# Delta rule: 64x64 products of neighbouring heads in opposite halves of the partitions, a 96-column product cut into 64 and 32, and a weight split moved behind the last level

### What is the reference?

```python
def gdn_mixer(xn, w_in, conv_w, a_log, dt_bias, o_gain, w_out):
    ...
    decay = jnp.where(causal, jnp.exp(jnp.where(causal, diff, 0.0)), 0.0)
    kb = kc * bc[..., None]
    vb = vc * bc[..., None]
    tri = jnp.where(strict, jnp.einsum('bhnld,bhnmd->bhnlm', kb, kc) * decay, 0.0) + jnp.eye(L, dtype=f32)
    u = lax.linalg.triangular_solve(tri, vb, left_side=True, lower=True)
    w = lax.linalg.triangular_solve(tri, kb * jnp.exp(gc)[..., None], left_side=True, lower=True)
    qk = jnp.einsum('bhnld,bhnmd->bhnlm', qc, kc) * decay
    ...
    def step(state, inp):
        uu, ww, qkk, qd, kd, dec = inp
        v_new = uu - jnp.einsum('bhld,bhdv->bhlv', ww, state)
        o = jnp.einsum('bhld,bhdv->bhlv', qd, state) + jnp.einsum('bhlm,bhmv->bhlv', qkk, v_new)
        state = state * dec[..., None, None] + jnp.einsum('bhld,bhlv->bhdv', kd, v_new)
        return state, o
    ...
    return (o * jax.nn.silu(z)) @ w_out
```

### What does the change do?

The change does four things. `ax6` and `xax6` write the 64x64 product of an even head to partitions 0 to 63 and that of an odd head to partitions 64 to 127, through the new function `sides`. Their evictions `x6` and `level6` become two each, one for even and one for odd heads, and the semaphores behind them count to two per tile. `xax5` does its product with 96 stationary columns as one with 64 and one with 32. VectorE's split of the third weight chunk (`split.dve(dve, 3)`) stands behind `level6` instead of before it.

```diff
--- before.py
+++ after.py
@@ -3692,25 +3692,35 @@
             pe.wait_ge(sem("g_up4"), 4 * q + 4)
             each_half(q, lambda h: split(2 + 2 * q, h), lambda th, h: am[:, th, :], lambda th, h: odd(up[:, th, :]), "ax5")
 
+        def sides(q, bank, lhs, right, done):
+
+            for h in range(VH):
+                side = slice(64 * (h % 2), 64 * (h % 2) + 64)
+                r = nc.tensor.matmul(ps[side, bank, 64 * h:64 * h + 64], lhs(VH * q + h), right(h), start=True, stop=True)
+            r.then_inc(sem("g_" + done), 1)
+
         def xax5(q):
             pe.wait_ge(sem("g_x5"), q + 1)
             pe.wait_ge(sem("g_low"), q + 1)
             x = mm.x[q]
-            each(q, lambda h: ps[0:96, 3 + 2 * q, 64 * h:64 * h + 64], lambda th, h: low[:, th, :], lambda th, h: x[:, h, :], "up5_mm")
+            for h in range(VH):
+                for b in (0, 64):
+                    n = 64 - b // 2
+                    r = nc.tensor.matmul(ps[b:b + n, 3 + 2 * q, 64 * h:64 * h + 64], low[:, VH * q + h, b:b + n], x[:, h, :], start=True, stop=True)
+            r.then_inc(sem("g_up5_mm"), 1)
             each(q, lambda h: ps[0:32, 2 + 2 * q, 32 * h:32 * h + 32], lambda th, h: x[:, h, 0:32], lambda th, h: low[:, th, 0:32], "low5_mm")
 
         def ax6(q):
             pe.wait_ge(sem("g_up5"), 2 * q + 2)
-            each(q, lambda h: ps[0:64, 3 + 2 * q, 64 * h:64 * h + 64], lambda th, h: am[64:P, th, 0:64], lambda th, h: up[64:P, th, 64:P], "ax6")
+            sides(q, 3 + 2 * q, lambda th: am[64:P, th, 0:64], lambda h: up[64:P, VH * q + h, 64:P], "ax6")
 
         def xax6(q):
-            pe.wait_ge(sem("g_x6"), q + 1)
+            pe.wait_ge(sem("g_x6"), 2 * q + 2)
             pe.wait_ge(sem("g_low5"), q + 1)
-            x = mm.x[q]
-            each(q, lambda h: ps[0:64, 2 + 2 * q, 64 * h:64 * h + 64], lambda th, h: low[0:64, th, 0:64], lambda th, h: x[0:64, h, :], "up6_mm")
+            sides(q, 2 + 2 * q, lambda th: low[0:64, th, 0:64], lambda h: mm.x[q][0:64, h, :], "up6_mm")
 
         def new_values(t, bank):
-            pe.wait_ge(sem("g_up6"), t + 1)
+            pe.wait_ge(sem("g_up6"), 2 * t + 2)
             if t == 0:
                 pe.wait_ge(sem("g_bv"), 1)
             for c in range(2):
@@ -3784,7 +3794,7 @@
         xax6(1)
         new_values(0, 6)
         next_state(0)
-        pe.wait_ge(sem("g_up6"), 2)
+        pe.wait_ge(sem("g_up6"), 4)
         from_state(2, QH, "ks_mm")
         read(0, 4)
         pe.wait_ge(sem("g_state"), 2)
@@ -3854,7 +3864,8 @@
         def x6(q):
             act.wait_ge(sem("g_ax6"), q + 1)
             act.wait_ge(sem("g_low5_mm"), q + 1)
-            copy(mm.x[q][0:64, :, :], heads8(3 + 2 * q)[0:64, :, :]).then_inc(sem("g_x6"), 1)
+            for i in range(2):
+                copy(mm.x[q][0:64, i:VH:2, :], heads8(3 + 2 * q)[64 * i:64 * i + 64, i:VH:2, :]).then_inc(sem("g_x6"), 1)
 
         def values(t, bank):
             for c in range(2):
@@ -3952,7 +3963,8 @@
 
         def level6(q):
             dve.wait_ge(sem("g_up6_mm"), q + 1)
-            v.tensor_copy(up[0:64, VH * q:VH * q + VH, 64:P], heads8(2 + 2 * q)[0:64, :, :]).then_inc(sem("g_up6"), 1)
+            for i in range(2):
+                v.tensor_copy(up[0:64, VH * q + i:VH * q + VH:2, 64:P], heads8(2 + 2 * q)[64 * i:64 * i + 64, i:VH:2, :]).then_inc(sem("g_up6"), 1)
 
         def root(t):
             dve.wait_ge(sem("g_sq"), 2 * t + 2)
@@ -3977,9 +3989,9 @@
         split.dve(dve, 2)
         level5(0)
         level5(1)
-        split.dve(dve, 3)
         level6(0)
         level6(1)
+        split.dve(dve, 3)
         dve.wait_ge(sem("g_bv"), 2)
         for c in range(2):
             dve.wait_ge(sem("g_ks_mm"), c + 1)
```

### Where does the old version spend its time?

The page is one execution under the profiler, slowest core; times in us unless marked ns, Lnnn a source line. Parts: engine busy times, 40 slices in busy tenths (PEclk is TensorE's granted clock), DMA queues, the critical chain, the costliest instruction groups (busy, mean ns, idle before and its releaser), DMA issues. The chain is left out here.

```text
span 1405.2 us, 19630 instructions
## 1 busy us (share of the span) xinstructions
PE 1320.7 (94%) x7848; PEld 1074.9 (76%) x7848; DVE 906.8 (65%) x1255; ACT 672.0 (48%) x968; POOL 218.3 (16%) x123
## 2 busy tenths in 40 slices
PE   6998889999999989899999989989999989989998
PEld 2784558678888786677888868978887878868987
DVE  1687895778778667668665474655455587554664
ACT  2544343264443355555443345655563767436561
POOL 0001551131000040304000001200001342500300
PEclk9999998999999989999999999999999999999999
DMA  8861560539889664367675449715543531038840
GB/s 313 308 205 49 179 242 2 194 128 319 282 298 310 219 193 169 132 202 232 225 241 182 148 117 207 223 50 158 186 143 107 184 133 61 32 101 169 213 148 30
DMA packets 160635, 247.24 MB, mean 176 GB/s; under 512 B 15064, under 2 KB 100028, under 8 KB 160032
## 3 DMA queue, kind: packets, MB, share of 16 engines
q1 hardware_dynamic: 159216, 239.61, 53.7%
q0 software_dynamic: 1328, 6.38, 1.2%
HBM read 244.86 MB, written 4.24 MB: 177 GB/s over the span
## 5 line engine op out<-in xcount | busy, mean ns | idle before, releaser
L199 DVE TENSOR_TENSOR w_lo<-w_raw,w_hi 128x2048 fp32r<-128x2048 f32 (+3 forms) x176 | 402.6, 2295 | 240.0 <-ACT w_hi L190 239.9
L217 PE MATMUL ps<-w_hi,act_hi 128*128 128x512 f32 (+4 forms) x1216 | 472.6, 389 | 16.1 <-DVE act_lo L877 6.4
L219 PE MATMUL ps<-w_hi,act_lo 128*128 128x512 f32 (+4 forms) x1216 | 462.8, 381 | 0.0
L218 PE MATMUL ps<-w_lo,act_hi 128*128 128x512 f32 (+4 forms) x1216 | 462.5, 380 | 0.0
L190 ACT CAST w_hi<-w_raw 128x2048 fp32r<-128x2048 f32 (+3 forms) x176 | 316.8, 1806 | 248.3 <-PE ps L219 206.9
L217 PEld LDWEIGHTS ps<-w_hi,act_hi 128*128 128x128 f32 x1216 | 230.8, 190 | 62.3 <-issue 15.6
L219 PEld LDWEIGHTS ps<-w_hi,act_lo 128*128 128x128 f32 x1216 | 230.3, 189 | 37.2
L218 PEld LDWEIGHTS ps<-w_lo,act_hi 128*128 128x128 f32 x1216 | 230.8, 190 | 34.4 <-issue 1.0
L684 POOL TENSOR_TENSOR nstat<-nstat,con 128x1 f32<-128x1 f32 x8 | 5.4, 680 | 416.9 <-DVE nstat L679 416.9
L217 PE MATMUL ps<-w_hi,ffn_gh 128*128 128x512 f32 x176 | 69.7, 396 | 0.0
L219 PE MATMUL ps<-w_hi,ffn_gl 128*128 128x512 f32 x176 | 68.6, 390 | 0.0
(11 more groups left out here) (516 smaller groups left out, 1734.2 us busy)
## 6 DMA issues: line engine op xcount, KB each, us to landing
w_raw<-in_ffn_w_in SPq DMA_DIRECT2D x88, 512.0 KB, 4.8
w_raw<-in_fox_w_in SPq DMA_DIRECT2D x32, 912.0 KB, 8.3
w_raw<-in_ada_w SPq DMA_DIRECT2D x28, 1024.0 KB, 5.9
w_raw<-in_ffn_w_out SPq DMA_DIRECT2D x20, 1024.0 KB, 5.4
w_raw<-in_rwkv_w_rkv SPq DMA_DIRECT2D x12, 1024.0 KB, 7.0
con<-in_ada_w SPq DMA_DIRECT2D x48, 256.0 KB, 5.2
w_raw<-in_gla_w_in SPq DMA_DIRECT2D x10, 896.0 KB, 4.7
w_raw<-in_gdn_w_in SPq DMA_DIRECT2D x10, 896.0 KB, 4.9
```

The lines of the kernel that those rows point to most:

```text
L199: self.nc.vector.tensor_tensor(lo[:, s, 0:c["nk"], 0:c["width"]], self.raw[:, c["slot"], 0:c["nk"], 0:c["width"]], hi[:, s, 0:c["nk"], 0:c ...
L217: nc.tensor.matmul(out(t)[:, 0:w], xh[:, k, tok], hi[:, s, j, 0:w], start=start, stop=False)
L218: nc.tensor.matmul(out(t)[:, 0:w], xh[:, k, tok], lo[:, s, j, 0:w], start=False, stop=False)
L219: return nc.tensor.matmul(out(t)[:, 0:w], xl[:, k, tok], hi[:, s, j, 0:w], start=False, stop=stop)
```

### How fast was the old version?

| | |
|---|---|
| three timed runs | 1404.78, 1406.06, 1406.11 us; median 1406.06 |
| the profiled execution | 1406.89 us; its span 1405.2 us |
| granted TensorE clock over the span | 0.981 |
| TensorE (PE) busy | 1320.7 us, 94% |
| VectorE (DVE) busy | 906.8 us, 65% |
| ScalarE (ACT) busy | 672.0 us, 48% |
| GpSimd (POOL) busy | 218.3 us, 16% |
| 1206 to 1212 us: PE busy | 6.00 of 6.00 us |
| 1212 to 1220 us: PE busy | 7.87 of 8.00 us |
| 1220 to 1235 us: PE busy | 11.54 of 15.00 us |

### Faster or slower?

Run time stayed within half a per cent, up by 0.38%.

The changed kernel took 1411.85 us at the median of 22 runs, against 1406.22 us for the kernel before in 22 runs. The ratio is 1.0038, with a 95% interval from 1.0026 to 1.0050: slower by 3.7 to 7.0 us, 5.3 us at the ratio itself. The forecast was 1404.2 us, from 1402.6 to 1405.8.

A forecast was written before the change was run, and what follows sets the result against it. It took TensorE as nearly the only bound up to the last 64x64 product, then VectorE's eviction. 1.0 + 0.9 + 0.5 + 0.4 - 0.4 - 0.5 = 1.9 us gave 1404.2 us, from 1402.6 to 1405.8.

The forecast's parts named there:

- the 96-column products, once cut, would take 1.0 us less over the two tiles: Level 5: each tile's 64 and 32 columns take about 1.05 us instead of 1.57, so 1.0 us over two tiles.
- 64x64 products in opposite halves: Level 6: 32 passes in 1.01 us instead of 1.94; 0.9 us from the first product, 0.5 us from the second.
- the earlier eviction: Level 6: VectorE, no longer in the weight chunk's split when the second product ends, evicts some 0.4 us earlier.
- two-part evictions: One eviction becomes two: ScalarE 0.77 us a tile against 0.58, VectorE some 0.85 against 0.66; 0.4 us added.
- waits: TensorE waits for ScalarE instead of working through the other tile: about 0.5 us added.
- The split behind level 6: VectorE's third split has free time behind the sixth level; moving it there saves some 0.4 us of lateness.
- The granted clock: Shorter bursts could lower the clock inside the delta rule: ten microseconds at half clock, about 1409 us; slower overall given 0.04.
- All behind would slide along: Behind the change, the same chain of products and evictions should slide with it; one delta rule layer, so once.

### Why was the prediction wrong?

The main cause of the measured loss is the 96-column product (`xax5`, in level 5 of the inverse) cut into 64 and 32 head by head. TensorE pays for every change between a 64-column and a 32-column product, and there are 15 in each of the two tiles. With nothing but this cut, the kernel before took 4.29 us more over levels 5 and 6, from the first `xax5` product to the new values (12.55 instead of 8.26), and was slower by 0.26% (0.06% to 0.46%); with the cut undone, the changed kernel was faster than before by 0.24% (0.06% to 0.42%).

- **The failed step: the 96-column products, once cut, would take 1.0 us less over the two tiles.** The forecast priced the 32 passes of mixed size at the rate of 32 passes that all had 64 columns (1.01 us). From the first tile's product to the second's it took 4.30 us instead of 2.12, so the term was +4.36 us for both tiles (8.60 us up to level 6 instead of 4.24) and not -1.0. The same products sorted by size took 2.40 us a tile, so a change of size costs 0.136 us. That sizes are what matters, and not places, is shown by the same 96 columns cut into three products of 32, each in another quarter: 0.93 us for a tile's 48 passes. The Trainium skill, TensorEngine Tiling (Array Packing), section Tiling Modes, lists 128x64 and 128x32 as different modes and says that "Changing tiling mode (not just tile) drains the TensorE". The trace agrees, and adds the price of 0.136 us, which the page doesn't give. That the array drains is the page's account; the trace shows only the time between weight loads.
- **64x64 products in opposite halves: right.** Level 6's two products were forecast from a stage that has them already. 32 passes took 1.17 us of weight loads instead of 1.94. From level 6's first product to the new values it took 3.20 us instead of 4.02: 0.82 us won. The forecast's terms for this part (0.9 and 0.5 won, 0.4 for the earlier eviction, 0.4 and 0.5 lost to two-part evictions and to waits) come to 0.9.
- **The split behind level 6: right together with the halves.** It was put at 0.4 us, read from how late VectorE was at the old pace of TensorE. With the halves alternating and the split back in its old place, level 6 took 4.20 us instead of 3.20, so behind the faster products it is worth 1.0 us, near the sum of the forecast's 0.4 and the 0.5 net of the halves. The alternating halves without it gained nothing (8.45 us over levels 5 and 6 against 8.26), and that kernel took 1411.84 us, 0.33% more than the kernel before (0.08% to 0.57%), though nothing was cut in it. The faster TensorE gets there, the more of the split is in the way. What the later split gives without the halves, no run shows.
- **The granted clock: named as the way to end slower, and it happened, but small.** The forecast gave 1409 us for ten microseconds of products at half clock inside the delta rule. In both profiles of the changed kernel the clock is near 0.5, the 1.2 GHz level, for some 3.4 us in the products of the new values. It costs 1.53 and 1.52 us there. Another 0.88 us (0.87 in the second profile) are lost where the output projection begins, where the kernel before has a fall too. Together with the 3.54 us from levels 5 and 6 (4.36 lost, 0.82 won), and with 0.05 us less behind, this gives the 5.90 us between the two profiles. The loss needs no fall of the clock in the new values: with the cut alone there was none, and the kernel was slower all the same.
- **All behind would slide along: right where the clock is the same.** The part from the new values to the first transpose for the projection takes 15.50 or 15.51 us in all five kernels whose clock stays at 1.00 there (the one before, the cut alone, the cut undone, sorted, and in thirds), and from the next layer's first transpose to the end the kernels before and after take 145.77 us each.

What stays open is what decides the fall of the clock in the new values. Ahead of it in the changed kernel came 8.6 us of level 5 with sparse weight loads, and then level 6 with waits of some 0.2 us each. With the cut alone, the same sparse level 5 was followed by a level 6 without waits, and the clock stayed at 1.00. With the halves alone and the split in its old place, level 5 was dense but TensorE idled for 1.20 us, and the clock fell. With the cut undone, level 6 had short waits too (0.39 and 0.19 us) behind a dense level 5, and the clock stayed. So neither sparse work nor short waits had it follow by themselves; both together did, and so did one long wait. The Trainium skill, TensorE: Matmul & The Clock Gate, Part 1, has a monitor that sets the clock by how busy TensorE has lately been; this fits, but one or two profiles of each kernel don't show it to be the cause. For the same reason the time that was lost or not lost where the projection begins (8.27 us with the cut undone, 9.29 before, 10.17 in the changed kernel) can't be put down to an edit.

Nor is it settled why three products of 32 columns, with the shortest stretch of all over the levels (6.11 us), took as long as the kernel before in whole (ratio 0.9982 to 1.0024). Its profile shows 0.92 us more than before at a clock of 0.67 where the projection begins. The granted clock over the whole span, averaged over its ten runs, was 0.9772, against 0.9799 for the kernel before. The halves alone stand likewise: 0.9762 over ten runs, against 0.9796 for the kernel before beside it. Where the clock was lost in the other runs no profile shows, so single microseconds won in this part can be outweighed elsewhere in the 1406.

### What carries over to other kernels?

Before a product is cut so that its pieces run beside each other in the array, look whether all pieces have one size: pieces of one size in changing places ran at 19 to 32 ns a pass, while each change of size cost 0.136 us, more than the cut could win. If sizes must be mixed, sort by size; but here even the sorted pieces took 2.40 us a tile against 2.12 in one piece, so leaving the product whole was better. An edit that makes one engine faster can be worth nothing until the other engine's unrelated work behind it is moved as well, so time the two together and apart.

### What did the runs show of the hardware?

- A change between products of 64 and of 32 stationary columns, all with 128 rows, costs TensorE 0.136 us (4.30 us a tile in alternating order, 2.40 sorted, 14 changes fewer). It doesn't show as idle time: PE is recorded busy for 11.28 of 11.80 us, and only the weight loads thin out, to 3.78 us for 31 passes, where 32 passes of 64 columns alone took 1.01.
- Products of 32 columns in three changing quarters took 19 ns a pass, against 36 to 38 ns for 32-column products all in one quarter (0.58 to 0.61 us for the 16 passes of level 5's lower product) and 31 to 32 ns for 64-column products in changing halves.
- A wait of 1.20 us, after 6.76 us of products in 7.25, was followed about 1 us after the restart by a fall of the granted clock: 1.00 in the first microsecond, then 0.53 and 0.50. The part up to the first transpose for the projection took 1.52 us more than at full clock. This is one profile of one kernel.
